# Eight pieces of 128x256 instead of one subtraction of 128x2048 on GpSimd, in an eight-core decoder step

## The chip, the cores and the metric

The kernel runs on the 8 cores of one Trainium2 chip, as one program without any exchange between the cores. The metric is device time in microseconds of the slowest core; lower is better.

## The reference

One inference step of a two-layer decoder trunk, in fp32: a prompt of 512 tokens and 8 samples of 4 new tokens each, width 1024. Layer 0 mixes tokens with a diagonal state-space scan and a gated linear unit, layer 1 with three groups of dilated window attention. Both layers then attend to 256 memory rows and run a SwiGLU feed-forward block:

```python
for i in range(DEPTH):                       # DEPTH = 2
    h = rms_norm(x, norm_mix_g[i])
    x = x + (ssm_mixer(h, ...) if i % 2 == 0 else attn_mixer(h, ...))
    x = x + mem_attn(rms_norm(x, norm_mem_g[i]), mem_k[i], mem_v[i], mem_w_q[i], mem_q_norm_g[i], mem_w_o[i])
    x = x + swiglu(rms_norm(x, norm_ffn_g[i]), ffn_w_in[i], ffn_w_out[i])

def mem_attn(h, mk, mv, w_q, q_g, w_o):
    q = rms_norm((h @ w_q).reshape(bt, L, MEM_HEADS, MEM_HEAD_DIM), q_g)      # 4 heads of 256
    s = einsum('blhd,bmhd->bhlm', q, mk) * MEM_HEAD_DIM ** -0.5
    o = einsum('bhlm,bmhd->blhd', softmax(s), mv)
    return o.reshape(bt, L, MEM_HEADS * MEM_HEAD_DIM) @ w_o
```

Of the attention layer, `attn_mixer` ends with a product with `attn_w_o` (512 x 1024). The change concerns how some of these weights (`mem_w_o` of both layers, `attn_w_o`, half of layer 1's `mem_w_q`) are prepared.

## The kernel before

Each core takes a part of the prompt's tokens and one sample; in layer 0 its tokens are T = 356 columns, in layer 1 from the attention on 92. Tokens lie along the free dimension, features along the partitions, eight tiles of 128 features.

**Weights in two parts.** Weights stream in as 124 *units* of 128 x 2048 words (eight tiles of 128 x 256), through SyncE's queue into a ring of slots in the tile `arena`. A product of fp32 accuracy is made of three fp32r matmuls (lines 496 to 498): high x high, high x low, low x high. For this each unit is split. ScalarE copies it into a rounded high part (`a_split`, the instruction at line 471), then VectorE subtracts the high part from the unit and writes the low part over the unit's own slot (`v_split`, line 477). For the twelve units in `POOL_UNITS` (line 113) GpSimd does that subtraction instead (`pool_split`, line 484). TensorE waits for a unit's low part in `await_split` (line 486).

**Which units GpSimd has, in the order of its queue** (the block `@block.gpsimd`, from line 2506). Layer 0's "mo" units 0 to 3 (the output product of the memory attention): 0 and 1, then two mask loads behind a wait on TensorE, then 2 and 3. Then the attention's new keys and values are stored. Then "wo" 0 and 1 (the attention's output product) and layer 1's "mq" 0 and 1 (its query product). Then two loads of the sample's memory cache (lines 2539 and 2540), and last layer 1's "mo" units 0 to 3.

**What runs beside them.** All order is written out by hand, one program for each engine, with semaphores between. A `Lane` keeps an engine's last semaphore step; `settle` makes the engine wait until its own last instruction is done.

- In `v_memattn`, for each of four heads, VectorE scales the query with the reciprocal of its length: `scaled` issues a reciprocal (line 782), then two products of query and reciprocal (L1687). The next instruction adds two squares for the next head's length (L760, the helper `tt`), which TensorE sums over partitions (L1460). Then come the softmax's maxima (L1671), scalings (L766, L1707) and the split of the result (L1721, and L1754 for the sample's part, which ends the stage).
- In `v_resid`, after "mo", for each of eight tiles VectorE adds the residual (L1320), sums squares (`v_sum`, again L760) and makes the low part of the next input (`v_low`, L1298). ScalarE squares each tile (L1279) after a wait on `v_sum`, and does the units' high parts in between.
- In `v_attn` the last instruction, L2418, makes the low part of the attention's output, for which the "wo" product waits.

Line 745, at the very start, is another pair of GpSimd products, 128x512 each, with a `settle` between them.

Of the kernel before, what the change touches and what calls it, by code (L numbers as in the profile page):

```python
# [21 lines left out]
F32 = mybir.dt.float32  # L22
F32R = mybir.dt.float32r
I32 = mybir.dt.int32
ALU = mybir.AluOpType
# [6 lines left out]
KT = D // P  # L32
# [90 lines left out]
def hybrid_step(nc, a, o):  # L123

    with ExitStack() as ctx:
        names = {}

        def S(name):
            if name not in names:
                names[name] = ctx.enter_context(nc.semaphore(name))  # L130
            return names[name]
# [58 lines left out]
        def A(first, n, pat=None, r=False, **kw):  # L190

            assert 0 <= first and first + n <= AR, (first, n)
            if r and (first, n) not in views:
                views[first, n] = nc.alloc_sbuf_tensor_at(f"round{first}_{n}", [P, n], F32R, offset=at["arena"] + 4 * first)
            v = views[first, n][:] if r else arena[:, first:first + n]
            return v.rearrange(pat, **kw) if pat else v
# [27 lines left out]
        def raw(n, kt=KT):  # L224
            return A(SLOT_AT[slot_no[n]], UNIT, "p (k c) -> p k c", k=kt)

        def w_hi(n, kt=KT):
            return A(HI_AT[hi_no[n]], UNIT, "p (k c) -> p k c", r=True, k=kt)

        def w_lo(n, kt=KT):  # L230
            return A(SLOT_AT[slot_no[n]], UNIT, "p (k c) -> p k c", r=True, k=kt)
# [248 lines left out]
        def pool_split(L, n):  # L480
            assert n in POOL_UNITS
            L.e.wait_ge(S("w_hi"), n + 1 - SPLIT0)
            L.settle()
            L.did(nc.gpsimd.tensor_tensor(w_lo(n), raw(n), w_hi(n).bitcast(F32), ALU.subtract), "w_split_pool")  # L484

        def await_split(pe, n):
            pooled = sum(p <= n for p in POOL_UNITS)
# [2019 lines left out]
        def _(pool):  # L2507
# [10 lines left out]

            pool.wait_ge(S("mv_out"), 32)
            pool_split(L, MQ[0] + 4)  # L2520
            pool_split(L, MQ[0] + 5)
            await_full(pool, ("po0", 0))
            pool.dma_start(smask, a["smask"]).then_inc(S("masks_here"), 16)
            pool.dma_start(qmask[0:NQ], a["qmask"]).then_inc(S("masks_here"), 16)
            pool_split(L, MQ[0] + 6)
            pool_split(L, MQ[0] + 7)

# [379 lines left out]
```

## Time and profile before

| what | value |
|---|---|
| median of three runs | 1052.99 us (1051.54 to 1056.1) |
| profiled execution, its own time | 1048.0 us |
| its span, slowest core (core 1) | 1046.2 us |
| spans of cores 0 to 7 | 1039.1, 1046.2, 1038.6, 1042.7, 1034.4, 1043.4, 1038.3, 1042.1 us |
| busy: PE / DVE / ACT / POOL | 88% / 60% / 44% / 7% |
| chain that ended last, by engine | PE 75%, DVE 12%, ACT 6%, issue 4%, DMA 1%, POOL 0% |

The profile is of one execution. The time is what the run reports, the span is from a core's first to last instruction; the difference is 1.8 us. A busy share is an average over stages; what ends a wait in a stage is read from the timelines and the chain. The names PE, DVE, ACT, POOL and SP in rows are TensorE, VectorE, ScalarE, GpSimd and SyncE. Where a row stands for several instructions in a row (x2), its time runs from the first's start to the last's end. A bracket behind a row of a timeline is the idle time of the engine before it and what ended that.

### The profile page before, as it was taken

To read this page: it belongs to the slowest core of one execution; us is meant where nothing else is said; L and a number is where in the kernel's file an instruction comes from. 1 tells how busy PE (TensorE), PEld (TensorE's weight loads), DVE (VectorE), ACT (ScalarE), POOL (GpSimd) and SP (SyncE) were. 2 spreads that over 40 slices of the span, in tenths; PEclk is the share of its full clock that TensorE was granted. 3 is DMA by queue.
4 is the path that set the end of the run, shared out by engine and by line. 5 is a ranking of instruction groups with operands and counts; after the bars stand their busy time and mean duration, and the time that the engine had idled before them with its cause. 6 is when DMAs were issued, how large, how long until landed. Compare 5 with 4: busy or idle time off the path is not lost.

```text
span 1046.2 us, 16471 instructions; the slowest of 8 cores (1034.4 to 1046.2 us)
## 1 busy us (share of the span) xinstructions
PE 924.6 (88%) x6707; PEld 863.5 (83%) x6707; DVE 629.8 (60%) x1113; ACT 462.6 (44%) x813; POOL 69.2 (7%) x42
## 2 busy tenths in 40 slices
PE   5699668789999689999999999989997975689998
PEld 4588667789999479999999999989895754479998
DVE  7996966365857537555555333567635346448884
ACT  2941632355755325333333233453433235357773
POOL 1000000000003021000000000000003325100000
PEclk9888898889999999999999999989997597688899
DMA  9524321465543023343343443554445059058981
GB/s 282 162 89 78 47 41 15 101 227 201 207 166 121 1 67 121 124 151 129 121 148 135 181 139 126 179 188 144 137 152 207 1 183 340 1 197 284 321 297 41
DMA packets 31435, 153.13 MB, mean 146 GB/s; under 512 B 3956, under 2 KB 12900, under 8 KB 15136
## 3 DMA queue, kind: packets, MB, share of 16 engines
q1 hardware_dynamic: 29296, 141.38, 41.6%
q0 software_dynamic: 1680, 10.44, 2.8%
q8 instruction: 53, 0.87, 0.3%
q10 hardware_dynamic: 384, 0.26, 0.1%
q14 instruction: 22, 0.18, 0.1%
HBM read 145.29 MB, written 2.59 MB: 141 GB/s over the span
## 4 chain that ended last, share of the span: by engine, by line
PE 75%; DVE 12%; ACT 6%; issue 4%; DMA 1%; POOL 0%; DVEq 0%; ACTq 0%
PE ps L496 18%; PE ps L498 18%; PE ps L497 18%; PE ps L597 3%; PE ps L1932 3%; DVE round L477 2%; PE ps L1207 2%; ACT arena L949 2%; ACT round L471 2%; DVE arena L760 2%; PE ps L1561 2%; PE ps L1191 2%; PE ps L1149 1%; PE ps L2312 1%; PE ps L1181 1%
## 5 line engine op out<-in xcount | busy, mean ns | idle before, releaser
L496 PE MATMUL ps<-round,round 128*128 128x356 f32 (+4 forms) x1368 | 433.2, 317 | 30.8 <-DVE round L477 16.7
L497 PE MATMUL ps<-round,round 128*128 128x356 f32 (+4 forms) x1368 | 427.5, 312 | 0.0
L498 PE MATMUL ps<-round,round 128*128 128x356 f32 (+4 forms) x1368 | 427.4, 312 | 0.0
L477 DVE TENSOR_TENSOR round<-arena,round 128x2048 fp32r<-128x2048 f32 (+1 forms) x104 | 233.8, 2250 | 127.2 <-ACT round L471 126.8
L496 PEld LDWEIGHTS ps<-round,round 128*128 128x128 f32 (+2 forms) x1368 | 250.2, 183 | 40.8 <-issue 18.1
L471 ACT ACTIVATE round<-arena 128x2048 fp32r<-128x2048 f32 (+1 forms) x116 | 217.9, 1880 | 112.3 <-PE ps L498 100.1
L497 PEld LDWEIGHTS ps<-round,round 128*128 128x128 f32 (+2 forms) x1368 | 250.5, 183 | 3.2 <-issue 0.3
L498 PEld LDWEIGHTS ps<-round,round 128*128 128x128 f32 (+2 forms) x1368 | 250.8, 183 | 2.8 <-issue 0.5
L597 PE MATMUL ps<-arena 128*128 128x256 f32 x256 | 64.6, 418 | 12.2 <-ACT arena L540 12.2
L597 PEld LDWEIGHTS ps<-arena 128*128 128x128 f32 x256 | 53.6, 212 | 20.8 <-issue 12.4
L760 DVE TENSOR_TENSOR arena<-arena 128x512 f32<-128x512 f32 (+9 forms) x115 | 55.3, 500 | 14.8 <-ACT arena L1371 6.2
L484 POOL TENSOR_TENSOR round<-arena,round 128x2048 fp32r<-128x2048 f32 x12 | 54.3, 4528 | 123.3 <-ACT round L471 86.1
L1855 DVE TENSOR_TENSOR arena<-ps,rstd 128x356 f32<-128x356 f32 x22 | 11.6, 529 | 65.5 <-PE ps L498 65.5
L1207 PE MATMUL ps<-sel_r,round 96*128 96x356 f32 x128 | 28.7, 397 | 19.5 <-issue 19.5
L1207 PEld LDWEIGHTS ps<-sel_r,round 96*128 96x128 f32 x128 | 27.6, 247 | 20.3 <-issue 20.3
L1825 ACT ACTIVATE arena<-arena 128x356 f32<-128x356 f32 x22 | 11.0, 502 | 60.8 <-DVE arena L1853 60.8
L1932 PE MATMUL ps<-round,round 128*92 128x256 f32 x264 | 33.5, 291 | 0.0
L1932 PEld LDWEIGHTS ps<-round,round 128*92 128x92 f32 x264 | 32.7, 168 | 0.0
L1279 ACT ACTIVATE arena<-xT 128x356 f32<-128x356 f32 (+1 forms) x40 | 16.2, 406 | 32.4 <-DVE xT L1320 20.4
L1320 DVE TENSOR_TENSOR xT<-xT,ps 128x92 f32<-128x92 f32 (+1 forms) x24 | 7.9, 337 | 28.3 <-PE ps L1266 15.5
L2156 ACT ACTIVATE arena<-ps 128x256 f32<-128x256 f32 (+3 forms) x20 | 6.9, 376 | 36.2 <-PE ps L498 36.1
L1191 PE MATMUL ps<-arena 64*65 64x128 f32 x384 | 21.8, 271 | 0.0
(322 smaller groups left out, 957.4 us busy)
## 6 DMA issues: line engine op xcount, KB each, us to landing
arena<-in_wstream SPq DMA_DIRECT2D x116, 1024.0 KB, 5.7
arena<-in_wstream SPq DMA_DIRECT2D x8, 768.0 KB, 5.3
arena<-arena SPq DMA_DIRECT2D x64, 64.0 KB, 2.9
arena<-in_xu SPq DMA_DIRECT2D x1, 2112.0 KB, 21.2
arena<-in_memT SPq DMA_DIRECT2D x2, 1024.0 KB, 10.5
arena<-in_ckT POOLq DMA_DIRECT2D x2, 1024.0 KB, 9.7
arena<-in_cv POOLq DMA_DIRECT2D x2, 1024.0 KB, 14.4
arena<-in_skT POOLq DMA_DIRECT2D x1, 1792.0 KB, 8.6
```

What stands on the lines that cost most here:

```text
L471: L.did(nc.scalar.activation(w_hi(n)[:, 0:t], raw(n)[:, 0:t], ACT.Copy), "w_hi")
L477: nc.vector.tensor_tensor(w_lo(n)[:, 0:t], raw(n)[:, 0:t], w_hi(n)[:, 0:t].bitcast(F32), ALU.subtract) \
L484: L.did(nc.gpsimd.tensor_tensor(w_lo(n), raw(n), w_hi(n).bitcast(F32), ALU.subtract), "w_split_pool")
L496: t.matmul(out, hi1, hi2, start=start, stop=False)
L497: t.matmul(out, hi1, lo2, start=False, stop=False)
L498: return t.matmul(out, lo1, hi2, start=False, stop=stop)
L597: ins = t.matmul(out, mem_gained[:, k, cs], whole[:, k], start=(k == 0), stop=(k == KT - 1))
L760: L.did(v.tensor_tensor(out, x, y, op), sem)
L949: L.did(nc.scalar.activation(usq[:, :, n], U[:, :, n], ACT.Square, accum_out=r8[:, n:n + 1]), "u_sq")
L1191: ins = t.matmul(b[2 * i2 + r][0:NY, P * g:P * g + P], s_[q[r], gp, 0:NY], CA[k % 2][j][q[r], gp, 1:9].rearrange("p t c -> p (t c)"), star ...
L1207: ins = nc.tensor.matmul(b[:, 0:T], y[0:NYR, s, P * f:P * f + P], sel[0:NYR, s, :], start=(s == 0), stop=(s == CH - 1))
L1932: ins = t.matmul(b, x_[:, tile], w_[:, k], start=False, stop=(tile == FT - 1 and x_ is alo1), skip_group_check=True)
```

## The change

In `pool_split`, the one subtraction of a unit becomes a loop over its eight tiles of 128 x 256. Before each piece GpSimd waits until its own last piece is done. The first seven count on GpSimd's own semaphore, which no other engine waits for; the last counts on `w_split_pool`, on which TensorE waits as before. So a unit is told ready as a whole, as before. No other engine's program changes, and GpSimd's queue has the same order, with eight instructions in each of twelve places.

```diff
         def pool_split(L, n):
             assert n in POOL_UNITS
             L.e.wait_ge(S("w_hi"), n + 1 - SPLIT0)
-            L.settle()
-            L.did(nc.gpsimd.tensor_tensor(w_lo(n), raw(n), w_hi(n).bitcast(F32), ALU.subtract), "w_split_pool")
+            lo, whole, hi = w_lo(n), raw(n), w_hi(n)
+            for k in range(KT):
+                L.settle()
+                L.did(nc.gpsimd.tensor_tensor(lo[:, k], whole[:, k], hi[:, k].bitcast(F32), ALU.subtract),
+                      "w_split_pool" if k == KT - 1 else None)
```

## Rows read from the trace of the kernel before

**Rows 1.** The page's head.

```profile
span 1046.2 us, 16471 instructions; the slowest of 8 cores (1034.4 to 1046.2 us)
```

**Rows 2.** Groups by line, engine POOL: xcount | busy us, mean ns | idle before, releasers.

```profile
L484 POOL TENSOR_TENSOR round<-arena,round 128x2048 fp32r<-128x2048 f32 x12 | 54.3, 4528 | 123.3 <-ACT round L471 86.1 <-issue 26.3 <-DMA out_swas<-arena 10.8
```

**Rows 3.** Timeline of DVE, 388 to 398: start us, us, engine, line, op, out<-in.

```profile
389.28 3.88 DVE L760 TENSOR_TENSOR rstd<-arena 128x356 f32<-128x356 f32 x1
...
394.19 0.53 DVE L760 TENSOR_TENSOR rstd<-rstd,arena 128x356 f32<-128x356 f32 x1
```

**Rows 4.** Timeline of POOL, 300 to 920: four of the twelve subtractions.

```profile
388.17 4.60 POOL L484 TENSOR_TENSOR round<-arena,round 128x2048 fp32r<-128x2048 f32 x1 [5.96 <-ACT round L471]
...
844.23 4.50 POOL L484 TENSOR_TENSOR round<-arena,round 128x2048 fp32r<-128x2048 f32 x1 [15.81 <-ACT round L471]
...
874.91 4.53 POOL L484 TENSOR_TENSOR round<-arena,round 128x2048 fp32r<-128x2048 f32 x1 [25.10 <-ACT round L471]
880.08 9.14 POOL L484 TENSOR_TENSOR round<-arena,round 128x2048 fp32r<-128x2048 f32 x2 [0.64 <-ACT round L471]
```

**Rows 5.** Line L745 (ns min/median/max) and the timelines of POOL and DVE, 14 to 18.

```profile
L745 POOL TENSOR_TENSOR arena<-arena x2: 1267/1295/1323, 15.0 to 16.4; 128x512 f32<-128x512 f32 x2
...
15.04 2.67 POOL L745 TENSOR_TENSOR arena<-arena 128x512 f32<-128x512 f32 x2 [12.44 <-DMA arena<-in_par]
...
16.39 0.19 DVE L773 SCALAR_TENSOR_TENSOR rstd<-rstd,arena 128x32 f32<-128x32 f32 x1
16.62 1.13 DVE L766 TENSOR_SCALAR rstd<-rstd 128x32 f32<-128x32 f32 x1
17.79 0.18 DVE L766 TENSOR_SCALAR rstd<-arena 128x32 f32<-128x32 f32 x1
```

**Rows 6.** Timeline of DVE, 340 to 344.

```profile
340.86 1.20 DVE L1687 TENSOR_TENSOR arena<-arena 128x356 f32<-128x356 f32 x2
```

**Rows 7.** Timelines of PE (392 to 402) and of ACT (394 to 397).

```profile
392.82 0.43 PE L496 MATMUL ps<-round,round 128*128 128x356 f32 x1 [0.30 <-POOL round L484]
...
401.65 0.43 PE L496 MATMUL ps<-round,round 128*128 128x356 f32 x1 [0.74 <-POOL round L484]
...
395.01 1.90 ACT L471 ACTIVATE round<-arena 128x2048 fp32r<-128x2048 f32 x1
```

**Rows 8.** Timeline of PE at 688; busy us of a stretch, PE first (0.52: granted clock).

```profile
688.75 0.36 PE L496 MATMUL ps<-round,round 128*92 128x256 f32 x1 [2.23 <-DVE round L477]
...
689.00:692.50 3.50, 3.50 (x19) 3.50 (x18) 3.11 (x7) 0.61 (x3) 0.00 (x0) 0.52 0.39 164
```

**Rows 9.** Timeline of DVE, 846 to 849.

```profile
846.63 2.49 DVE L2418 TENSOR_TENSOR round<-arena,round 128x368 fp32r<-128x368 f32 x1 [0.73 <-ACT round L2446]
```

**Rows 10.** Timeline of DVE, 873 to 890.

```profile
873.46 0.42 DVE L1687 TENSOR_TENSOR small<-small,arena 128x92 f32<-128x92 f32 x2
...
878.63 1.09 DVE L1687 TENSOR_TENSOR small<-small,arena 128x92 f32<-128x92 f32 x2
879.82 0.25 DVE L760 TENSOR_TENSOR small<-small 128x92 f32<-128x92 f32 x1
...
882.12 2.74 DVE L1687 TENSOR_TENSOR small<-small,arena 128x92 f32<-128x92 f32 x2
884.96 4.36 DVE L760 TENSOR_TENSOR small<-small 128x92 f32<-128x92 f32 x1
```

**Rows 11.** Timeline of DVE at 376 and at 912.

```profile
376.08 0.19 DVE L1754 TENSOR_TENSOR round<-arena,round 128x32 fp32r<-128x32 f32 x1 [0.41 <-ACT round L1656]
...
912.26 2.16 DVE L1754 TENSOR_TENSOR round<-small,round 128x32 fp32r<-128x32 f32 x1 [0.41 <-ACT round L1656]
```

**Rows 12.** Core 0, timeline of DVE, 866 to 884.

```profile
868.01 2.62 DVE L1687 TENSOR_TENSOR small<-small,arena 128x92 f32<-128x92 f32 x2
870.74 4.37 DVE L760 TENSOR_TENSOR small<-small 128x92 f32<-128x92 f32 x1
...
880.26 3.25 DVE L1687 TENSOR_TENSOR small<-small,arena 128x92 f32<-128x92 f32 x2
```

## The prediction

> **What bounds the kernel now.** I read the page's head and the chain that ended last first: the slowest core's span is 1046.2 us [rows 1], and that chain runs mostly through TensorE; so an edit on GpSimd counts only where TensorE waits for GpSimd or for an engine that GpSimd holds up. Next, the groups by line: line 484, twelve subtractions of 128x2048, 4.53 us each on average [rows 2]. Then VectorE's timeline beside them. There L760, an addition of 128x356 with both inputs in SBUF, takes 0.53 us when GpSimd is quiet and 3.88 us at 389.28 [rows 3]. GpSimd's subtraction runs from 388.17 to 392.77 [rows 4], and the addition ends 0.39 us after it. So **a VectorE instruction with two SBUF inputs doesn't run while GpSimd's subtraction does; it waits for its end**. The same shows at 846.63, 878.63, 882.12, 884.96 and 912.26 [rows 9 to 11]. VectorE is on the path at most of these places, since TensorE's next matmuls take what it makes. That is one thing the change touches; the other is when the split units themselves are ready. TensorE waited for those only twice: 0.30 us at 392.82 and 0.74 us at 401.65 [rows 7].
>
> **What a piece costs.** No row shows 128x256. Two do show the constant part: L745, 128x512, takes 1.295 us, and two of them with a wait on the first between them take 2.67 us together, which leaves 0.08 us between them [rows 5]. With L484's mean of 4.53 us [rows 2] the slope is (4528 - 1295) / 1536 = 2.105 ns a column, and a piece is 1295 - 256 x 2.105 = 756 ns. The lower bound is an eighth of 4.53, 0.57 us (no constant part); the upper is far off, L745's own 1.30. I take 0.756, since 512 columns is the nearest row and the line passes through it. A unit is then 8 x 0.756 + 7 x 0.08 = 6.61 us instead of 4.53, plus what VectorE takes in between; at the lower bound 5.09 us.
>
> The Trainium skill (GPSIMD Engine Reference, § 3.1 Elementwise — side-by-side cycle accounting) puts an elementwise operation with two inputs at about 2.6 cycles an element at 1.2 GHz and 128x2048 at 4497 ns, the latter as the trace has it. By it a piece would be an estimated 0.555 + 0.06 = 0.615 us and the sum below would lie close to the first rival's; L745's rows ask for a larger constant, so I stay with 0.756.
>
> **Does VectorE get in between two pieces?** Two places say yes. Between the two L745, 0.08 us apart, VectorE's L773 ran at 16.39 and took 0.19 us; the next instruction, L766, a TENSOR_SCALAR with a single SBUF input, then waited 1.13 us instead of 0.18 for the second L745's end [rows 5]. And between the two subtractions that begin at 880.08 (9.14 us together [rows 4], so 0.14 apart), both of VectorE's L1687 got through: the pair ends at 882.12 + 2.74 = 884.86, and the L760 behind it waits for the second subtraction [rows 10]. So a door opens after each piece, wide enough for a short pair. An instruction that arrives at any moment waits half a piece, 0.38 us; one that follows right behind a pair finds the next piece running, 0.65 us.
>
> **The sum, stage by stage, on core 1.**
>
> 1. *First layer's "mo" units 0 and 1 (328 to 343 us).* TensorE needs these only once all four heads are through, long after. The second would end near 343.4 instead of 341.2. The pair L1687 at 340.86 takes 1.20 us [rows 6] against about twice 0.53 less some overlap, a stall of 0.2; it becomes 0.38, and of the TENSOR_SCALARs after it one would wait another 0.38. **+0.5** (0 to 1.5).
>
> 2. *Units 2 and 3 (388 to 402).* Here TensorE waits for the units, so the longer subtraction is paid. Unit 2 starts at 388.17 as now, and ends 6.61 us later plus 0.5 for two VectorE instructions let in: 395.3, so TensorE resumes 2.5 us later than 392.82. Its two tiles take 401.65 - 0.74 - 392.82 = 8.1 us [rows 7], to 403.4. Unit 3's high part (L471 at 395.01 [rows 7]) comes some 1.1 us sooner, because the L760 that held it back is not stalled for 3.35 us; its pieces run from 395.8 to 395.8 + 6.61 + 0.8 = 403.2. TensorE goes on at 403.4 instead of 401.65: +1.75. A TensorE gap of 2.23 us at 688.75 was followed by 3.5 us at 0.52 of the clock, its lower level [rows 8]; here that would cost 1.75 us more. No row tells whether this gap does the same, so I put half of it: **+2.6** (0.25 with the cheap piece, 3.5 with the slow clock).
>
> 3. *Units of "wo" and "mq" (805 to 849).* The first three end long before TensorE needs them. The fourth, 844.23 to 848.73 [rows 4], holds L2418 at 846.63 for 2.49 us [rows 9]; L760 of nearly that size takes 0.53, so 1.95 us is a stall, and TensorE's next matmul waits for it. It becomes 0.38: **-1.6** (-1.7 to -1.2). The fourth unit ends some 2.1 us later, but its product is the second of a stage that starts at 849. The two cache loads queued behind it on GpSimd's queue go out as much later; only the sample's scores need them, behind all of stage 4's heads, so I cost that at nothing.
>
> 4. *Second layer's "mo" units 0 to 2 (875 to 889).* Every L1687 pair (normally 0.42) and every L760 (0.25) is on the path to the next head's matmuls. The stalls are 1.09 - 0.42 = 0.67, 2.74 - 0.42 = 2.32 and 4.36 - 0.25 = 4.11 [rows 10], 7.10 in all. After: three units of pieces keep GpSimd busy into 896, over three pairs at 0.38, two L760 at 0.65, and, as the softmax comes under them, some three TENSOR_SCALARs at 0.38: 3.58. **-3.5** (-4.5 to +1.2). On core 0 the stalls are 2.20, 4.11 and 2.83 [rows 12], so -5.6.
>
> 5. *Unit 3 (909.88).* L1754 takes 2.16 us at 912.26 against 0.19 for the first layer's [rows 11]; 1.97 becomes 0.38: **-1.6** (-1.7 to -1.2). On core 0 nothing is stalled there, which makes +0.4.
>
> Sum on core 1: 0.5 + 2.6 - 1.6 - 3.5 - 1.6 = **-3.6 us**; on core 0: 0.5 + 2.6 - 1.6 - 5.6 + 0.4 = -3.7. The two agree, so I move the slowest core by as much. The profiled execution, 1048.0 us (span 1046.2 and 1.8 around it), would become 1044.4; it lies 5.0 us below the median of the three runs, 1052.99, to which I apply the change: **1049.4 us**.
>
> **The rivals.**
>
> *Cheap pieces.* The constant part is small and a piece takes 0.57 us. Stage 2 then loses 0.25 us only (unit 2 ends at 393.8, the tiles at 401.9), stage 1 0.2, and stalls are 0.28 and 0.48: -1.7, -4.45 and -1.7 for stages 3 to 5. Together -7.4: 1045.6 us. For it: VectorE was working beside both L745, so 1.295 may hold some waiting. Against: the instructions let in there have 32 columns and run for 0.19 us, too little to account for all of the constant part, 0.22 us in each of the two.
>
> *VectorE loses at every door.* Each instruction with SBUF operands pays a whole piece, also the second of a pair: stage 1 +1.5, stage 2 with the slow clock +3.5, stage 3 -1.2, stage 4 six of the L1687, two L760 and three TENSOR_SCALARs at 0.756 = 8.3 against 7.10, +1.2, stage 5 -1.2. Together +3.8: 1056.8 us. Against it stands the pair at 884.86.
>
> *The door stays shut (the other side).* If the next piece takes the memory before VectorE can, whenever it is queued close enough, eight pieces act as one subtraction of 6.61 us. Place: all five stages. Unit 3 of stage 2 starts about 2 us later than now and ends at 405.6, +3.95; stage 3 +2.1; the third unit of stage 4 ends at 894.9 instead of 889.2, +5.6; stage 5 +2.1; stage 1 +0.5. Together +14.2: 1067.2 us. It decides where the time between pieces falls below what VectorE needs to get in; 0.08 us was enough at 16.39, and GpSimd waits on its own last piece before each, as there.
>
> **How the numbers follow.** Forecast 0.45, cheap pieces 0.32, a loss at every door 0.15, shut door 0.08. A measurement of this kernel can tell about 0.5%, 5.3 us, from no change. Faster by more: most of the cheap case (0.27) and the better part of the forecast (0.13), 0.40. Slower by more: the shut door and the worst of the loss at every door, 0.10. Within: 0.50. The range leaves out the shut door, the upper half of the loss at every door and the best of the cheap case: 1044.5 to 1055 us. Both signs lie in it; the forecast's own range, with its clock term and piece between their bounds, is 1046.5 to 1052.
>
> **What would show it.** Pieces of about 0.76 us, 0.08 us apart, 96 of them; the unit at 388 ready about 2.5 us after TensorE asks for it and TensorE's wait for GpSimd up from 1.0 us to 3 or more; L2418 and L1754 under 1 us; L760 at 885 under 1.2 us and TensorE's gaps before L1460 at 880 to 890 several us shorter. Pieces at 0.6 us would make the second stage's loss vanish; a VectorE instruction stalled over 2 us by GpSimd would make the door argument wrong; and a stage after 850 that is not shorter would make the forecast wrong.

## The result, and the profile after

The changed kernel takes **1044.61 us** (median of six runs, 1043.87 to 1047.31), the kernel before, measured again beside it, 1052.26 us (six runs, 1050.19 to 1056.1). The ratio is 0.993, its 95% interval 0.9909 to 0.9952: between 5.1 and 9.6 us less. The time lies in the predicted range, 0.1 us above its lower end; the forecast was 1049.4 against the 1052.99 of the first three runs, so the gain is about twice the one named. In the code after, every line below the loop stands 3 higher: L760 is L763, L1687 is L1690, L1754 is L1757, L2418 is L2421 and the matmul L496 is L499.

The page of the changed kernel: its head, and GpSimd's subtraction among the groups by line (columns as in [rows 2]).

```profile
span 1043.1 us, 16555 instructions; the slowest of 8 cores (1034.7 to 1043.1 us)
...
L486 POOL TENSOR_TENSOR round<-arena,round 128x256 fp32r<-128x256 f32 x96 | 72.1, 751 | 98.5 <-ACT round L471 54.5 <-issue 26.3 <-DMA out_swas<-arena 10.8
```

The subtractions now keep GpSimd busy for 72.1 us instead of 54.3, and the program is shorter all the same. A mean piece takes 751 ns. The same line by itself, on the slowest core (core 4; ns min/median/max), and who waits for it (us in total, times; PEld is TensorE's loading of weights):

```profile
L486 POOL TENSOR_TENSOR round<-arena,round x96: 716/726/1122, 329.6 to 912.9; 128x256 fp32r<-128x256 f32 x96
...
  PEld ps L499: 2.8, 2
  PE ps L499: 2.2, 1
```

An undisturbed piece takes 726 ns, the median; the mean holds those in which VectorE was let in, up to 1122 ns. TensorE's matmuls wait for GpSimd once, by 2.2 us here and 2.81 on core 1 (1.9 to 2.8 over the cores); on core 1 they waited twice before, by 0.30 and 0.74 [rows 7].

**Where time was lost: units 2 and 3.** Core 1, timeline of GpSimd (start us, us, engine, line, op; a bracket is the idle time before and what ended it). Unit 2, the fourth of "wo" and "mq", then the second layer's first three in one row, and its last:

```profile
391.50 7.11 POOL L486 TENSOR_TENSOR round<-arena,round 128x256 fp32r<-128x256 f32 x8 [5.96 <-ACT round L471]
...
845.91 6.76 POOL L486 TENSOR_TENSOR round<-arena,round 128x256 fp32r<-128x256 f32 x8 [10.31 <-ACT round L471]
...
874.86 19.53 POOL L486 TENSOR_TENSOR round<-arena,round 128x256 fp32r<-128x256 f32 x24 [20.97 <-ACT round L471]
903.57 6.44 POOL L486 TENSOR_TENSOR round<-arena,round 128x256 fp32r<-128x256 f32 x8 [9.18 <-ACT round L471]
```

Timelines of TensorE on the same core, at unit 2, at the matmul behind L2421, in the heads of the second layer, and behind L1757:

```profile
398.66 0.43 PE L499 MATMUL ps<-round,round 128*128 128x356 f32 x1 [2.81 <-POOL round L486]
...
849.22 0.44 PE L499 MATMUL ps<-round,round 128*92 128x512 f32 x1 [1.92 <-DVE round L2421]
...
883.18 0.74 PE L1463 MATMUL ps<-small,ones 128*128 128x92 f32 x2 [2.88 <-DVE small L763]
...
906.52 0.33 PE L499 MATMUL ps<-round,round 128*92 128x256 f32 x1 [1.60 <-DVE round L1757]
```

Unit 2 takes 7.11 us instead of 4.60 [rows 4], and TensorE starts 0.05 us after its end. There is one wait, not two: unit 3 is done before TensorE asks. Before, on the same core, the gaps that answer to the other three were these:

```profile
849.48 0.61 PE L496 MATMUL ps<-round,round 128*92 128x512 f32 x1 [3.88 <-DVE round L2418]
...
889.38 0.74 PE L1460 MATMUL ps<-small,ones 128*128 128x92 f32 x2 [8.66 <-DVE small L760]
...
914.79 0.49 PE L496 MATMUL ps<-round,round 128*92 128x256 f32 x1 [3.57 <-DVE round L1754]
```

So the gap behind L2418 falls from 3.88 to 1.92 us, the longest in the second layer's heads from 8.66 to 2.88, and the one behind L1754 from 3.57 to 1.60. After the change, the stretches behind the waits at 398.66 and 849.22 (busy us of PE, PEld, DVE, ACT and POOL, then the granted clock, DMA share and GB/s):

```profile
398.60:402.00 3.40, 3.34 (x13) 3.34 (x14) 0.00 (x0) 0.63 (x1) 2.46 (x5) 0.60 0.40 166
849.20:852.60 3.40, 3.38 (x9) 2.16 (x10) 0.00 (x0) 0.00 (x0) 3.09 (x5) 0.59 0.75 263
```

After both, TensorE worked mostly at the lower of its two levels. At the second place that isn't so on every core; on core 0, where the gap is 1.92 us as well, the same stretch reads:

```profile
846.30:849.80 3.50, 3.45 (x15) 2.45 (x16) 0.00 (x0) 0.43 (x1) 3.19 (x5) 1.00 0.87 353
```

Before, that gap was 3.88 us on core 1 and the clock fell behind it on all eight cores (0.50 to 0.55 in the next 3.4 us); after, it is full on four.

**Where time was gained.** Core 1, timeline of VectorE; the first two rows answer to [rows 6] and what follows there, the third stands beside unit 2's pieces, the fourth answers to [rows 9], those from 878 on to [rows 10], the last to [rows 11]:

```profile
343.38 1.95 DVE L1690 TENSOR_TENSOR arena<-arena 128x356 f32<-128x356 f32 x2
345.36 0.58 DVE L1701 COPY arena<-arena 128x32 f32<-128x32 f32 x1
...
392.61 0.82 DVE L763 TENSOR_TENSOR rstd<-arena 128x356 f32<-128x356 f32 x1
...
848.32 0.54 DVE L2421 TENSOR_TENSOR round<-arena,round 128x368 fp32r<-128x368 f32 x1 [0.73 <-ACT round L2449]
...
878.52 0.56 DVE L1690 TENSOR_TENSOR small<-small,arena 128x92 f32<-128x92 f32 x2
879.19 0.60 DVE L763 TENSOR_TENSOR small<-small 128x92 f32<-128x92 f32 x1
...
881.70 0.73 DVE L1690 TENSOR_TENSOR small<-small,arena 128x92 f32<-128x92 f32 x2
882.53 0.60 DVE L763 TENSOR_TENSOR small<-small 128x92 f32<-128x92 f32 x1
...
885.31 0.42 DVE L1690 TENSOR_TENSOR small<-small,arena 128x92 f32<-128x92 f32 x2
885.77 0.59 DVE L1701 COPY small<-small 128x32 f32<-128x32 f32 x1
...
889.67 0.87 DVE L1710 TENSOR_SCALAR small<-small 92x256 f32<-92x256 f32 x1
...
905.97 0.19 DVE L1757 TENSOR_TENSOR round<-small,round 128x32 fp32r<-128x32 f32 x1 [0.41 <-ACT round L1659]
```

In the second layer's heads nothing of VectorE's waits much longer than half a microsecond; before, single instructions stood still for 2 to 4 us. The pairs wait 0.14, 0.31 and 0 (0.42 is a free pair), the L763 behind the first two 0.35 each (0.25 is free), the COPY 0.41 (L1701 otherwise takes 0.18), L1710 once 0.29 and once 0.52 (otherwise 0.35). Added up over the second layer's four units, these stalls were 9.1 to 9.2 us on six cores before (7.3 and 11.1 on the others); after, they are 2.4 to 2.9 us on every core.

**The balance by stretches.** Each stretch runs from the start of one TensorE matmul to the start of another; the two are the same matmuls, by their count, in every kernel. The times name the place on core 1 before. Figures are us, medians of the eight cores in one profiled execution.

| stretch | before | after | after, second profile | GpSimd's subtractions in it |
|---|---|---|---|---|
| 320 to 376 | 55.4 | 56.6 | 56.5 | layer 0 "mo" 0, 1 |
| 376 to 386 | 10.2 | 10.9 | 10.9 | none |
| 386 to 410 | 24.1 | 27.4 | 27.1 | layer 0 "mo" 2, 3 |
| 839 to 857 | 19.0 | 15.8 | 15.7 | fourth of "wo" and "mq" |
| 872 to 915 | 43.8 | 37.0 | 34.3 | layer 1 "mo" 0 to 3 |
| sum | 152.5 | 147.7 | 144.5 | |

Before rounding the five come to -4.7 us, and to -7.9 with the second profile, that of the change run again below. (The profiled executions' own times, 1048.0 and 1044.93 us, are 3.1 us apart at their slowest cores, but they don't stand alike to their medians: 4.3 us below 1052.26, and 0.3 above 1044.61.) The two profiles of one program differ in the last stretch by the clock. Its final part, from 900 to 915 on core 1 before, takes 14.9, 12.4 or 10.8 us; it is told apart by these rows of the changed kernel (core 2, then core 1) and of the second profile (core 1), columns as above:

```profile
892.50:907.40 14.90, 10.84 (x54) 8.10 (x53) 5.17 (x21) 4.76 (x14) 4.82 (x8) 0.50 0.01 1
```

```profile
894.10:906.50 12.40, 8.57 (x54) 5.95 (x54) 4.96 (x21) 4.84 (x14) 2.99 (x5) 0.72 0.01 1
```

```profile
884.90:895.70 10.80, 7.02 (x54) 5.08 (x52) 4.96 (x21) 4.69 (x14) 2.64 (x4) 0.88 0.01 2
```

All three hold the same 54 matmuls, at a mean granted clock of 0.50, 0.72 and 0.88. The measured 5.1 to 9.6 us less overlaps what these stretches give. In the long dense stage behind them, 930 to 1040, the executions differ by up to 6 us without any subtraction of GpSimd's in it (at the median core 107.4 us before and 107.9 after, 101.3 to 101.8 in the profiles of the experiments). So the experiments below are read by the stretches and by rows; the intervals of their whole times are wide.

### The profile page after: what moved, and what is told of

Same layout as the page of the kernel before. It is cut to its first block, busy times and chain, and to the rows that moved or that the text cites. A ratio compares the mean times of both kernels' runs of the same rounds, so it can differ in the third digit from the quotient of the medians.

```text
span 1043.1 us, 16555 instructions; the slowest of 8 cores (1034.7 to 1043.1 us)
## 1 busy us (share of the span) xinstructions
PE 931.6 (89%) x6707; PEld 871.3 (84%) x6707; DVE 616.4 (59%) x1113; ACT 462.8 (44%) x813; POOL 87.0 (8%) x126
## 4 chain that ended last, share of the span: by engine, by line
PE 77%; DVE 11%; ACT 6%; issue 4%; DMA 1%; POOL 1%; DVEq 0%; ACTq 0%
PE ps L499 18%; PE ps L501 18%; PE ps L500 18%; PE ps L600 3%; PE ps L1935 3%; PE ps L1210 2%; DVE round L477 2%; ACT arena L952 2%; ACT round L471 2%; DVE arena L763 2%; PE ps L1564 2%; PE ps L1194 2%; PE ps L1152 1%; PE ps L1184 1%; PE ps L2315 1%
## 5 line engine op out<-in xcount | busy, mean ns | idle before, releaser
L499 PE MATMUL ps<-round,round 128*128 128x356 f32 (+4 forms) x1368 | 436.0, 319 | 28.9 <-DVE round L477 16.2
L499 PEld LDWEIGHTS ps<-round,round 128*128 128x128 f32 (+2 forms) x1368 | 253.1, 185 | 39.0 <-issue 15.5
L500 PEld LDWEIGHTS ps<-round,round 128*128 128x128 f32 (+2 forms) x1368 | 253.5, 185 | 3.2 <-issue 0.3
L501 PEld LDWEIGHTS ps<-round,round 128*128 128x128 f32 (+2 forms) x1368 | 253.6, 185 | 2.8 <-issue 0.5
L486 POOL TENSOR_TENSOR round<-arena,round 128x256 fp32r<-128x256 f32 x96 | 72.1, 751 | 98.5 <-ACT round L471 54.5
L600 PEld LDWEIGHTS ps<-arena 128*128 128x128 f32 x256 | 53.8, 213 | 21.1 <-issue 12.4
L763 DVE TENSOR_TENSOR arena<-arena 128x512 f32<-128x512 f32 (+9 forms) x115 | 55.3, 500 | 15.6 <-ACT arena L1374 7.0
L2159 ACT ACTIVATE arena<-ps 128x256 f32<-128x256 f32 (+3 forms) x20 | 6.9, 376 | 36.2 <-PE ps L501 36.1
## 6 DMA issues: line engine op xcount, KB each, us to landing
arena<-in_ckT POOLq DMA_DIRECT2D x2, 1024.0 KB, 10.2
```

The source lines that it names most:

```text
L486: L.did(nc.gpsimd.tensor_tensor(lo[:, k], whole[:, k], hi[:, k].bitcast(F32), ALU.subtract), "w_split_pool" if k == KT - 1 else None)
L499: t.matmul(out, hi1, hi2, start=start, stop=False)
L500: t.matmul(out, hi1, lo2, start=False, stop=False)
L501: return t.matmul(out, lo1, hi2, start=False, stop=stop)
L600: ins = t.matmul(out, mem_gained[:, k, cs], whole[:, k], start=(k == 0), stop=(k == KT - 1))
L763: L.did(v.tensor_tensor(out, x, y, op), sem)
```

## The experiments

The theory: VectorE's instructions wait for the end of the GpSimd instruction that is running, and eight ends stand where one stood; what is lost, is lost where TensorE waits for the unit itself. The rivals: the waiting of GpSimd on its own pieces is what lets VectorE in; the number of pieces matters by itself; and the gain at L2421 is the moment at which it arrives, not half a piece.

**Units 2 and 3 whole.** Everything in pieces but the two units that TensorE waits for. The edits in this section are shown against the changed kernel; "..." marks lines left out.

```diff
-            for k in range(KT):
+            step = KT if n in (UNO[("mo", 0, 2)], UNO[("mo", 0, 3)]) else 1
+            for k in range(0, KT, step):
                 L.settle()
-                L.did(nc.gpsimd.tensor_tensor(lo[:, k], whole[:, k], hi[:, k].bitcast(F32), ALU.subtract),
-                      "w_split_pool" if k == KT - 1 else None)
+                L.did(nc.gpsimd.tensor_tensor(lo[:, k:k + step], whole[:, k:k + step], hi[:, k:k + step].bitcast(F32), ALU.subtract),
+                      "w_split_pool" if k + step == KT else None)
```

> First layer's mo units 2 and 3 in one subtraction each, the other ten units in eight pieces. Doors theory (VectorE gets in between pieces; the change loses where TensorE waits for these two units): the stretch from 388 us to the tile after 402 is 3.5 us shorter than in the change, TensorE waits 0.3 and 0.7 us for GpSimd there and its clock doesn't fall; L760 stalls 3.4 and 3.8 us again but off the path. Ratio to the kernel before 0.9895 (0.993 of the change less 3.5 us). Rival (the change's gain is the clock's or chance, and pieces cost nothing in that stretch): ratio 0.993 and the stretch unchanged.

Measured: the stretch 386 to 410 is back at 24.07 us on all cores, with waits of 0.30 and 0.74; 872 to 915 stays short at 36.2. Ratio 0.9926 (0.9885 to 0.9968). The stretch does what the theory says; the interval is too wide to tell it from the change's own. One core gave more. L2422 (the subtraction that was L2418) takes 0.54 on seven cores; on core 7 it came 6 ns after a piece had begun (by the two records' starts):

```profile
849.78 1.12 DVE L2422 TENSOR_TENSOR round<-arena,round 128x368 fp32r<-128x368 f32 x1 [0.74 <-ACT round L2450]
```

It waits for nearly the whole piece, and only for that one.

**The complement: pieces for units 2 and 3 alone.** The lines left out take `k:k + step`, as above.

```diff
-            for k in range(KT):
+            step = 1 if n in (UNO[("mo", 0, 2)], UNO[("mo", 0, 3)]) else KT
+            for k in range(0, KT, step):
...
```

> Only first layer's mo units 2 and 3 in eight pieces, the other ten in one subtraction each. Theory: the stretch from 386 to 410 is as long as in the change (27.1 to 27.7 us, or 26.1 where the clock doesn't fall), 3.3 us over the kernel before; the stretches 839 to 857 and 872 to 915 are as in the kernel before (19.0 and 42 to 44 us). Rival (the clock or another stage makes the difference): one of these falls to the change's 15 to 16.5 or 37 us.

Measured: 386 to 410 takes 27.1 us on all cores, and the wait is there again:

```profile
392.72 0.43 PE L500 MATMUL ps<-round,round 128*128 128x356 f32 x1 [2.81 <-POOL round L487]
```

839 to 857 (18.6) and 872 to 915 (43.1) are as before, where the change run again on the same chip has 15.7 and 34.3; L2422 takes 2.49 again. Only two times were taken, 1046.67 and 1058.89 us, so there is no ratio. So the loss of 3.0 us and the gains are independent: the first belongs to these two units, the others to the rest.

**Units 2 and 3 on VectorE.**

```diff
-POOL_UNITS = sorted([UNO[("mo", l, j)] for l in range(2) for j in range(4)]
+POOL_UNITS = sorted([UNO[("mo", l, j)] for l in range(2) for j in range(4) if l or j < 2]
...
-            pool_split(L, MQ[0] + 6)
-            pool_split(L, MQ[0] + 7)
```

> The same two units are subtracted by VectorE, one 128x2048 each, ahead of the residual tiles; GpSimd keeps ten units in eight pieces. Doors theory: TensorE doesn't wait for either unit, since VectorE's 2.3 us end near 390.5 and 399 before TensorE asks at 392.3 and 400.4; 4.5 us less than the change, ratio 0.9885. Rival (VectorE is itself the bound of that stretch): two times 2.3 us come onto the path, and the ratio is 0.994 or more.

Measured: 386 to 410 takes 22.50 us on all cores, 1.6 less than before the change and 4.9 less than with it; ratio 0.9929 (0.9895 to 0.9963). VectorE needs 2.29 us for a unit, half of the 4.5 that GpSimd takes in one subtraction, and the L763 behind it takes its free 0.53 us (core 1, VectorE):

```profile
394.69 2.29 DVE L477 TENSOR_TENSOR round<-arena,round 128x2048 fp32r<-128x2048 f32 x1 [2.36 <-ACT round L471]
...
397.52 0.53 DVE L763 TENSOR_TENSOR rstd<-arena 128x356 f32<-128x356 f32 x1
```

**No wait between the pieces.** GpSimd waits once ahead of a unit; TensorE waits for eight counts a unit.

```diff
+            L.settle()
             for k in range(KT):
-                L.settle()
-                L.did(nc.gpsimd.tensor_tensor(lo[:, k], whole[:, k], hi[:, k].bitcast(F32), ALU.subtract),
-                      "w_split_pool" if k == KT - 1 else None)
+                L.did(nc.gpsimd.tensor_tensor(lo[:, k], whole[:, k], hi[:, k].bitcast(F32), ALU.subtract), "w_split_pool")
...
-                pe.wait_ge(S("w_split_pool"), pooled)
+                pe.wait_ge(S("w_split_pool"), KT * pooled)
```

> Eight pieces, but GpSimd doesn't wait on its own last piece before the next; every piece counts on the semaphore on which TensorE waits for eight times the count. If the wait between pieces opens the door: pieces follow at under 0.73 us without a gap, a unit takes some 5.8 us and holds VectorE out for all of it: L760 near 885 and L2418 stall over 3 us, and the ratio is 1.003 or more. If the end of each instruction opens it: stalls of at most 0.8 us as in the change, units some 0.6 us shorter, and a ratio of 0.991 to 0.993.

Measured: a piece's record now mostly begins 30 to 45 ns before the last one's ends (median 38); three units take 16.95 us on core 1 instead of 19.53. VectorE gets in all the same, but one instruction at an end (core 1, VectorE):

```profile
880.21 1.26 DVE L1689 TENSOR_TENSOR small<-small,arena 128x92 f32<-128x92 f32 x2
881.58 0.59 DVE L762 TENSOR_TENSOR small<-small 128x92 f32<-128x92 f32 x1
...
887.98 1.43 DVE L1689 TENSOR_TENSOR small<-small,arena 128x92 f32<-128x92 f32 x2
```

The pair takes 1.26, 1.02 and 1.43 us, where the change has 0.56, 0.73 and 0.42: its second half waits for a further piece. Up to 900, the second layer's stage takes 24.8 us, 2.7 more than with the change and 4.5 less than before. So the end of each instruction is the door, and the wait only widens it; the rival by which the wait is what opens it falls. TensorE's wait for unit 2 is 2.14 us, and 386 to 410 takes 24.9 us on four cores, where the clock stays full behind the wait, and 26.4 on the other four, where it falls (0.58 to 0.61 in the next 3.5 us). Ratio 0.9956 (0.9893 to 1.0018), which settles nothing.

The Trainium skill (SBUF — State Buffer, Who interferes with whom) says that VectorE's second port pair is shared with GpSimd, that a VectorE instruction with two SBUF inputs contends there with a GpSimd instruction that reads SBUF, and that the pair is an exclusive lock, not shared out. The rows agree, down to the piece: 1.12 us where the piece had just begun, never more than the rest of the one running for a single instruction.

**Four pieces of 128x512.**

```diff
-            for k in range(KT):
+            step = 2
+            for k in range(0, KT, step):
...
```

> Four pieces of 128x512 for every unit. Doors theory: a piece takes 1.27 us, a unit 5.3 to 5.7; stalls of VectorE up to 1.2 us, some 1.8 times those of the change; stage at 388: TensorE waits 1.6 us for unit 2 instead of 2.8. Stage 872 to 914 gains some 4 us against the kernel before instead of 6 to 8. Ratio 0.994 to 0.996. Rival (only the number of doors counts, and two per unit would do): ratio 0.993 or below.

Measured: pieces of 1268 ns (median), units of 5.3 to 5.7 us; TensorE waits 1.42 us for unit 2, the clock doesn't fall, and 386 to 410 takes 24.18 us. VectorE's stalls reach 1.0 us and sum to 4.7 on core 1. The stretch 872 to 915 takes 37.5, hardly more than with eight, but that is the clock of its last part, 12.4 us instead of 14.9: up to 900 it takes 25.1 us, 3.0 more than with eight and 4.2 less than before, as was expected. Ratio 0.9922 (0.9897 to 0.9947), at its middle under what was expected. By the stretches four pieces serve as well as eight: the 3.0 us that they lose in the second layer they spare at unit 2 (27.1 to 24.2). The number of pieces matters by the length of one, which sets both.

**The doors moved.** In "mq" 1 and the last "mo" unit, the first and last pieces have 128 columns, so that the ends between fall 128 columns, 0.27 us, earlier.

```diff
-            for k in range(KT):
+            late = n in (UNO[("mq", 1, 1)], UNO[("mo", 1, 3)])
+            cuts = [0] + list(range(128, UNIT, 256)) + [UNIT] if late else list(range(0, UNIT + 1, 256))
+            for c0, c1 in zip(cuts, cuts[1:]):
...
```

> In the second mq unit of layer 1 and in mo unit 3 of layer 1 the pieces are 128 columns first, then seven of 256, then 128 last; all other units as in the change. In the change L2421 (the low part of the attention's output) comes 2.40 us after the unit's start on every core, which is three pieces of 0.80, so it stands at a door and takes 0.54 us without a stall. Theory (a door's place decides, and an arrival inside a piece waits for its end): the doors now lie at 0.54, 1.34, 2.15 and 2.95 us, L2421 arrives 0.26 us into a piece, takes 0.85 to 0.95 us on all cores, and TensorE's gap after it is 2.2 to 2.35 us instead of 1.92. L1757, 4.39 us after its unit's start on most cores, arrives near a piece's end and takes 0.2 instead of 0.40. Rival (VectorE is served ahead of GpSimd's next read, wherever it arrives): both as in the change, 0.54 and 0.40.

Measured, on core 1 (L2425 is the subtraction that was L2418; the second row is from TensorE's timeline):

```profile
L2425 DVE TENSOR_TENSOR round<-arena,round x1: 859/859/859, 844.9 to 844.9; 128x368 fp32r<-128x368 f32 x1
...
846.25 0.45 PE L503 MATMUL ps<-round,round 128*92 128x512 f32 x1 [2.33 <-DVE round L2425]
```

It takes 0.85 to 0.86 us on all cores instead of 0.54, and TensorE's gap is 2.2 to 2.3 us instead of 1.92. That was expected: it arrives 2.40 us after its unit's start on every core, which is three pitches of 0.803 us (a piece and the gap of 0.078; 845.91 and 848.32 in the rows of the change), so that in the change it stands exactly at a door, and here 0.26 us into a piece. Of the rivals, this one holds: what L2421 gains by the pieces depends on the moment at which it arrives. The other half missed: L1761 (was L1754) takes 0.51 on all cores, not 0.2. In the change it comes 2.40 us after its unit's start (core 1, at a door, 0.19) or after 4.39 us (the other seven, 0.37 us into a piece, 0.40), and the later arrival was expected; here it came after 2.40 us on all eight cores. That too is 0.26 us into a piece, and it loses the same 0.32 us as L2425. One time was taken, 1040.07 us.

**The best of both, and the change once more.** Four layer-0 units without pieces: 0 and 1 whole on GpSimd, 2 and 3 on VectorE. Beside it, on the same chip, the change itself.

```diff
-POOL_UNITS = sorted([UNO[("mo", l, j)] for l in range(2) for j in range(4)]
+POOL_UNITS = sorted([UNO[("mo", l, j)] for l in range(2) for j in range(4) if l or j < 2]
...
-            for k in range(KT):
+            step = KT if n < UNO[("wo", 0)] else 1
+            for k in range(0, KT, step):
...
-            pool_split(L, MQ[0] + 6)
-            pool_split(L, MQ[0] + 7)
```

> First layer's mo units 0 and 1 in one subtraction each on GpSimd, units 2 and 3 on VectorE, the other eight units in eight pieces. By the stretches of the runs so far against the kernel before: 320 to 376 unchanged (the change has +1.2), 386 to 410 -1.6 (the change +3.3), 410 to 420 unchanged (+0.5), 839 to 857 -2.5 to -4, 872 to 915 -6.8. Sum -11 to -12 us, ratio 0.989; 5 us less than the change. Rival (stretches don't add, TensorE's clock takes it back in the dense stages): ratio 0.993 as the change.

> The change itself once more, on the chip of the runs beside it: ratio 0.991 to 0.995, TensorE's wait for GpSimd at 390 us 1.9 to 2.8 us, the stretch 386 to 410 at 26.1 to 27.7 us.

Measured: ratio 0.9897 (0.9852 to 0.9943) for the first, 0.9924 (0.9877 to 0.9971) for the change. The intervals overlap, so the times alone don't rank the two. By stretches, against the change on the same chip: 320 to 376 takes 55.4 instead of 56.5, 386 to 410 takes 22.5 instead of 27.1, together 5.7 us less; 872 to 915 goes the other way in this pair, 36.1 against 34.3, which is the clock of its last part again.

The second profile of the change also shows what the wait at unit 2 costs by itself. On cores 0 and 1, TensorE's matmul after the wait, and the stretch behind it:

```profile
391.46 0.43 PE L499 MATMUL ps<-round,round 128*128 128x356 f32 x1 [2.81 <-POOL round L486]
...
391.40:394.90 3.50, 3.44 (x14) 3.45 (x15) 0.00 (x0) 0.63 (x1) 2.56 (x5) 0.66 0.40 169
```

```profile
394.16 0.43 PE L499 MATMUL ps<-round,round 128*128 128x356 f32 x1 [2.81 <-POOL round L486]
...
394.10:397.60 3.50, 3.44 (x21) 3.44 (x22) 0.00 (x0) 0.64 (x1) 2.56 (x5) 1.00 0.41 169
```

The wait is the same; the clock falls on one core and not on the other. 386 to 410 takes 27.11 and 25.57 us there, so the fall costs 1.54 us and the wait itself some 1.5.

## Why the prediction was right, and where its sizes were off

**Mechanism.** "A door opens after each piece" holds, for a pair as well: the second layer's L1690 takes 0.42 to 0.73 us. The shut door and the loss at every door are both out; neither allows stalls of 2.4 to 2.9 us in all. The rival of cheap pieces named a total, -7.4 us, that lies closer to the -7.65 between the medians than the forecast's; but its reason, a piece of 0.57 us and a loss of 0.25 us in stage 2, is not what came.

**Where it was luck.** The size was off by half: 3.6 us was named and 7.65 came. The time lies outside the forecast's own range, 1046.5 to 1052, and inside the stated one by 0.1 us; three of the six runs lie below that range's end of 1044.5. That the measured time fell inside is luck, and so is stage 2's unit, which took just the 7.11 us that were put: its pieces came shorter than 756 ns, and VectorE took more in between.

**The piece.** 756 ns and 0.08 us apart was the step; 726 ns undisturbed, 751 in the mean and 78 ns apart is what came. The 30 ns too many are L745's: an undisturbed 128x512 takes 1268 ns in the kernel of four pieces, where L745's mean was 1295 beside VectorE, and the same line through 1268 gives 725 ns. By the figures of the Trainium skill (GPSIMD Engine Reference, § 3.1 Elementwise — side-by-side cycle accounting) a piece was estimated at 615 ns; the measurement decides for the line through L745.

**Stage 2.** That TensorE would wait for unit 2 by 2.5 us more, 2.8 in all, is what the trace shows (2.81 on core 1), and TensorE no longer waits for unit 3, so that the waits for both stay under the 3 us named as a sign. The term was mis-sized in its clock: half of the penalty was counted, while the clock was down behind the wait on seven of eight cores, and on six in the second profile. +2.6 was put, +3.3 came, +3.0 in the second profile; the bound of 3.5 was the nearer value to the first. On five cores of the first profile the clock was down before the wait already (0.81 to 0.86 in the 5 us that end with the gap's start), so +3.0 is the cleaner figure. Of the +3.0 and +3.3 of the two profiles of the change, about half is the clock.

**The step that failed in size:** "an instruction that arrives at any moment waits half a piece, 0.38 us; one that follows right behind a pair finds the next piece running, 0.65 us". The arrivals aren't at any moment. A unit and the VectorE instruction beside it are both released by ScalarE (the brackets at 845.91 and 848.32 name its lines 471 and 2449), and the time between them is the same on all cores, or one of two. L2421 comes at a door and loses nothing, which is luck too: 6 ns later, on one core, it lost 0.58 us, and with the doors 0.27 us earlier it loses 0.32. In stages 4 and 5, core 1 shows 0.45 us for the three pairs (1.14 was put), 0.70 for the two L763 (1.30), 1.22 for the COPY and the TENSOR_SCALARs (1.14) and nothing for L1757 (0.38): 2.4 us instead of 3.96. The stretch 872 to 915 has -6.8 us for the -5.1 of the two terms.

**What was not counted: the clock behind L2421.** The stall of 1.95 us goes, and wholly. But with TensorE's gap down from 3.88 to 1.92 us, four of eight cores keep the full clock behind it. The stretch lost 3.2 us where -1.6 stood: 15.0 us on cores with the full clock, 16.5 on the others, 19.0 before.

**Stage 1** costs +1.2 us, not +0.5 (the bound was 1.5). In the kernels with units 0 and 1 whole the stretch is back at 55.4 and 55.5, so the cost is the pieces'. On core 1 the pair L1690 takes 1.95 us where it took 1.20 [rows 6], and L1701's COPY behind it 0.58 instead of 0.18, together 1.15. The pair before it is longer by 0.82 us as well (0.97 to 1.79), but from its start to that of the next pair it is 7.36 us both times, so that costs nothing.

Together: +0.7 (stage 1), +0.7 (stage 2), -1.6 (stage 3) and -1.7 (stages 4 and 5) against the sum of -3.6 make -5.5; the +0.8 at 376 to 386 makes it the -4.7 above. That stretch takes 9.4 us or 10.9 on a core, which is the clock (on core 1, 1.00 before and 0.84 after), and 9.4 at the median with units 0 and 1 whole. What the rest of the -7.65 us between the medians is, one profile can't tell. The second profile's extra 3.2 us lies mostly in the clock of the last part of 872 to 915. Why the clock falls on one core and not on another stays open.

## What to carry to other kernels

Cut a long GpSimd operation with operands in SBUF into pieces where VectorE, on the path, works beside it: GpSimd's busy time rises (54.3 to 72.1 us here), and what VectorE loses beside the last four units falls from some 9 us to about 2.5. Leave it whole, or give it to VectorE, where TensorE waits for its result: the longer unit and the clock behind the gap cost 3 us in one place. Before putting half a piece on each arrival, look whether the two engines start from the same event; if so, the stall is one of a few fixed numbers, which a shift of the cuts changes.

## What the hardware showed that was not expected

- Without a wait, GpSimd's pieces mostly overlap by 30 to 45 ns in the records, and VectorE is still let in at each end: one instruction, where a gap of 78 ns lets a pair through.
- The piece into which VectorE is let pays for it: 726 ns becomes about 900 beside an addition of 356 columns, and 1122 beside L2421.
- A COPY between SBUF buffers waits for the pieces too, as a TENSOR_SCALAR was seen to do in [rows 5]: L1701 takes 0.59 us for 0.18, L1710 up to 0.87 for 0.35.
- After the same gap of 2.81 us, the granted clock of the following 3.5 us was 0.66 on one core and 1.00 on another. Behind TensorE's wait for unit 2 it stayed full on all eight cores after 1.42 us (four pieces), fell on four after 2.14 (no wait between pieces) and on all eight after 2.81 with pieces for units 2 and 3 alone.
